# Two heads by two query blocks a step in the attention of a hybrid decoder block, with tokens ordered by residue

**Profile.** The page is one execution under the profiler, slowest core; times in us unless marked ns, Lnnn a source line. Parts: engine busy times, 40 slices in busy tenths (PEclk is TensorE's granted clock), DMA queues, the critical chain, the costliest instruction groups (busy, mean ns, idle before and its releaser), DMA issues. The chain is left out here.

```text
span 685.2 us, 10781 instructions; the slowest of 8 cores (676.8 to 685.2 us)
## 1 busy us (share of the span) xinstructions
PE 631.0 (92%) x4003; PEld 536.9 (78%) x4003; DVE 468.0 (68%) x1047; ACT 326.5 (48%) x629; POOL 17.7 (3%) x25
## 2 busy tenths in 40 slices
PE   4999998998999999998998759879999999999993
PEld 4886887887887777887874348669999999999782
DVE  4899965968954888356853647659877786875313
ACT  5784312433344422323653773448665665664332
POOL 1000300000000000201000000000000000000000
PEclk9999999999999999999999769979999999999997
DMA  7863253512466232683834569346555565550001
GB/s 210 235 195 92 71 153 126 169 57 88 149 173 170 78 93 78 145 214 105 273 33 52 200 186 288 133 133 253 220 220 220 201 240 197 206 187 33 0 1 62
DMA packets 49656, 101.69 MB, mean 148 GB/s; under 512 B 16261, under 2 KB 22981, under 8 KB 46452
## 3 DMA queue, kind: packets, MB, share of 16 engines
q1 hardware_dynamic: 49604, 101.00, 47.7%
HBM read 92.03 MB, written 10.76 MB: 150 GB/s over the span
## 5 line engine op out<-in xcount | busy, mean ns | idle before, releaser
L92 PE MATMUL ffn_bank<-tail_x_hi,tail_up_hi 128*128 128x258 f32 x352 | 100.5, 286 | 1.4 <-PEq L63 1.4
L94 PE MATMUL ffn_bank<-tail_x_hi,tail_up_lo 128*128 128x258 f32 x352 | 100.3, 285 | 0.0
L93 PE MATMUL ffn_bank<-tail_x_lo,tail_up_hi 128*128 128x258 f32 x352 | 100.1, 284 | 0.0
L971 ACT CAST proj_x_hi<-proj_x_raw 128x512 fp32r<-128x512 f32 (+1 forms) x72 | 43.5, 605 | 105.3 <-DMA proj_x_raw<-in_x_by_residue 54.7
L1113 DVE TENSOR_TENSOR proj_x_lo<-proj_x_raw,proj_x_hi 128x512 fp32r<-128x512 f32 (+1 forms) x72 | 48.5, 674 | 58.5 <-ACT proj_x_hi L971 42.2
L92 PE MATMUL proj_bank<-proj_x_hi,proj_w_hi 128*128 128x512 f32 (+1 forms) x160 | 62.4, 390 | 8.8 <-DVE proj_x_lo L1113 8.8
L2100 DVE TENSOR_TENSOR tail_up_lo<-tail_up_lo_raw,tail_up_hi 128x2048 fp32r<-128x2048 f32 x22 | 50.4, 2290 | 28.6 <-ACT tail_up_hi L2096 28.6
L92 PEld LDWEIGHTS ffn_bank<-tail_x_hi,tail_up_hi 128*128 128x128 f32 x352 | 67.7, 192 | 2.5 <-issue 1.7
L93 PEld LDWEIGHTS ffn_bank<-tail_x_lo,tail_up_hi 128*128 128x128 f32 x352 | 68.0, 193 | 0.7
L94 PEld LDWEIGHTS ffn_bank<-tail_x_hi,tail_up_lo 128*128 128x128 f32 x352 | 67.5, 192 | 0.0
L94 PE MATMUL proj_bank<-proj_x_hi,proj_w_lo 128*128 128x512 f32 (+1 forms) x160 | 59.6, 372 | 0.0
(11 more groups left out here) (362 smaller groups left out, 1457.7 us busy)
## 6 DMA issues: line engine op xcount, KB each, us to landing
tail_up_lo_raw<-in_ffn_w_up SPq DMA_DIRECT2D x22, 1024.0 KB, 6.9
ffn_down_lo_raw<-in_ffn_w_down SPq DMA_DIRECT2D x22, 512.0 KB, 3.5
proj_x_raw<-in_x_by_residue SPq DMA_DIRECT2D x32, 256.0 KB, 2.8
proj_x_raw<-in_x_by_token SPq DMA_DIRECT2D x32, 256.0 KB, 3.1
proj_w_raw<-in_w_in SPq DMA_DIRECT2D x24, 256.0 KB, 3.8
value_rows<-proj_v_rows SPq DMA_DIRECT2D x16, 256.0 KB, 4.2
att_v_far<-value_rows SPq DMA_DIRECT2D x1, 4096.0 KB
whole_w_out<-in_w_out SPq DMA_DIRECT2D x8, 512.0 KB, 9.1
```

The costliest lines, as they stand in the source:

```text
L92: pe.matmul(out, left[0], right[0], start=first, stop=False)
L93: pe.matmul(out, left[0], right[1], start=False, stop=False)
L94: return pe.matmul(out, left[1], right[0], start=False, stop=last)
L971: nc.scalar.copy(x_hi[:, slot, 0:width], x_raw[:, slot, 0:width]).then_inc(x_hi_ready, 1)
```

**Old kernel.**

- time, median of 3 runs: 686.71 us (685.03 to 687.32)
- span of the profiled execution: 685.2 us (cores from 676.8 us)
- busy: PE, PEld, DVE, ACT, POOL: 631.0, 536.9, 468.0, 326.5, 17.7 us
- mean granted TensorE clock, slowest core: 0.964
- DMA: 49,656 packets, 101.69 MB; 16,261 packets under 512 B
- 330 to 440 us alone: 11,357 packets, 18.76 MB; 7,394 under 512 B
- branch results stored: 24 transfers of 66.0 KB, 5.0 us each to landing

**Computes.**

```python
HEAD_DIM = 64
N_ATTN_HEADS = 8
DILATED_BRANCHES = ((128, 1), (512, 4), (2048, 16))   # (window, dilation)
ATTN_BLOCK = 128
...
def dilated_branch(q, k, v, rel_bias, window, dil):
    """Causal dilated window attention: query t sees t, t-dil, ..., t-window."""
    ...
    s = jnp.einsum('brcqhd,brckhd->brchqk', qb, kw).astype(jnp.float32) * (Dh ** -0.5)
    s = s + jnp.transpose(bias, (2, 0, 1))
    s = jnp.where(valid, s, NEG_INF)
    m = jnp.max(s, axis=-1, keepdims=True)
    e = jnp.exp(s - m)
    den = jnp.sum(e, axis=-1)
    o = jnp.einsum('brchqk,brckhd->brcqhd', e, vw.astype(jnp.float32))
    o = o / jnp.swapaxes(den, -1, -2)[..., None]
    lse = jnp.swapaxes(m[..., 0] + jnp.log(den), -1, -2)
...
def dilated_attention(q, k, v, rel_bias):
    """LongNet mixture: branch outputs weighted by their softmax denominators."""
    ...
    wts = jax.nn.softmax(jnp.stack(lses), axis=0)
    o = jnp.sum(wts[..., None] * jnp.stack(outs), axis=0)
...
    # one layer: attention, spatial gating (SGU) and an S5 state-space layer share one input projection
    z = rms_norm(h, norm_attn_g[i]) @ w_in[i]
    ...
    mix = jnp.concatenate([rms_scale(y_attn), rms_scale(y_sgu), rms_scale(y_ssm)], axis=-1) * branch_norm_g[i]
    h = h + mix @ w_out[i]
    h = h + conv_ffn(rms_norm(h, norm_ffn_g[i]), ...)
    gate = jax.nn.sigmoid(rms_norm(h, norm_ple_g[i]) @ ple_w_gate[i])
    h = h + gate * (p[i] @ ple_w_proj[i])
```

**Patch.** A step of the near and middle branches now takes two heads by two query blocks (or two residues): four score matmuls on 64 rows and 64 columns of the array each, two reductions, two exponentials, four transposes in one bank, one copy of 512 columns, eight value matmuls of 65 columns, and one copy of the result. Far and halo units go two to a step. Queries are no longer spread into block diagonals for the near branch. Keys, biases and values are ordered by residue modulo 16, so all branches read runs of contiguous keys; near and middle biases are loaded raw and reordered on VectorE, one row of biases per head. Values are stored with a column of ones for each head, so the value matmul also gives the denominator; the accumulation in the exponential and its copies go. Attention's first score waits for the reordered and masked biases, and the middle values load after that. Results of the near and middle branches leave in longer pieces. The output weights for the gating and state-space rows are asked for after the near steps and split from step 13 on.

```diff
-                if VALUES <= sweep < KEYS:
-                    source = x_by_residue[sweep - VALUES, k]
+                if sweep == FIRST:
+                    source = x_last[k]
                 else:
-                    source = x_by_token[keys_of(max(sweep, KEYS)), k][:, BANK - width:]
+                    source = x_by_residue[(sweep - VALUES) % GROUPS_OF_TOKENS, k]
...
+            def store_norms(g):
+                sp.wait_ge(rstd_ready, VALUES + g + 1)
+                part = slice(g * TILES, (g + 1) * TILES)
+                sp.dma_start(norms.rearrange("(r m) -> m r", r=RESIDUES)[:, part], rstd[:, part], allow_slow_non_contiguous=True).then_inc(norms_stored[g], DMA)
...
+            sp.wait_ge(ahead.masked, 1)
+            ahead.load_mid_values(sp)
...
+            nc.gpsimd.memset(v_rows.rearrange("p t (h c) -> p t h c", c=VROW)[:, :, :, 0:1], 1.0).then_inc(ones_column_set, 1)
...
-                nc.scalar.activation(v_rows[:, t], bank[t][:, :], ACT.Copy, scale=rstd[:, r:r + 1]).then_inc(v_copied, 1)
+                nc.scalar.activation(v_rows[:, t].rearrange("p (h c) -> p h c", c=VROW)[:, :, 1:], bank[t].rearrange("p (h c) -> p h c", c=HEAD),
+                                     ACT.Copy, scale=rstd[:, r:r + 1]).then_inc(v_copied, 1)
...
-                if QUERIES_AT <= s < QUERIES_AT + 2:
-                    if s == QUERIES_AT:
-                        dve.wait_ge(ahead.cleared, 2)
-                    ahead.spread_near(s - QUERIES_AT)
-                    ahead.spread_mid(s - QUERIES_AT)
+                if s == QUERIES_AT:
+                    dve.wait_ge(y_ready, Q)
+                    ahead.spread_mid()
+                if s == PLAIN_AT:
+                    dve.wait_ge(ahead.loaded, ahead.loads * DMA)
+                    ahead.order_plain()
                 if s == MASKS_AT:
-                    dve.wait_ge(ahead.mask_loaded, DMA)
-                    dve.wait_ge(ahead.loaded, ahead.loads * DMA)
-                    for i in range(2):
-                        ahead.add_mask(i, masks)
+                    dve.wait_ge(ahead.mask_loaded, 2 * DMA)
+                    ahead.add_mask(0, masks)
                 if s == MASKS_AT + 1:
+                    ahead.add_mask(1, masks)
+                if s == MASKS_AT + 2:
...
+        self.near_bias = late.put("near_bias", [P, HEADS, NEAR_KEYS])
+        self.q_mid = late.put("q_mid", [P, PAIRS, MID, QB])
+        raw = Shelf(keep, LATE_AT + BLOCKS * 2 * VALS * 4 + LINE, LATE_AT + 2 * BLOCKS * 2 * VALS * 4)
+        self.near_raw, self.mid_raw = (raw.put(n, [P, HEADS, NEAR_KEYS]) for n in ("near_raw", "mid_raw"))
+        self.halo_near_raw, self.halo_mid_raw = (raw.put(n, [P, NEAR_KEYS]) for n in ("halo_near_raw", "halo_mid_raw"))
...
+    def near_rows(self, first, i):
+
+        per = 16 // 2
+        return self.values[first:first + NEAR_KEYS].rearrange("(m r) d -> r m d", r=16)[i * per:(i + 1) * per]
+
+    def mid_rows(self, first, i, r, n):
+
+        return self.values[first:first + 4 * NEAR_KEYS].rearrange("(m i r) d -> i m r d", i=4, r=4)[i, :, r:r + n]
...
+    def order_plain(self):
+        self.nc.vector.tensor_copy(self.near_bias.rearrange("p h (r m) -> p h r m", m=NEAR_M), self.near_raw.rearrange("p h (m r) -> p h r m", m=NEAR_M))
...
+        def near_keys(p, first):
+            m = first // 16
+            return keys[:, p].rearrange("d (r m) -> d r m", m=PER_RES)[:, :, m:m + NEAR_M]
+
+        def mid_keys(p, r, first):
+            m = first // 16
+            return keys[:, p].rearrange("d (i r m) -> d i r m", r=MID, m=PER_RES)[:, :, r, m:m + MID_M]
+
+        def half(tile, e):
+            return tile[e * HEAD:(e + 1) * HEAD]
+
+        for two in range(BLOCKS // 2):
+            blocks = range(2 * two, 2 * two + 2)
             for p in range(PAIRS):
-                first = T - OWN - P + blk * QB
-                unit("pair", P, [q_near[:, p, blk]], [keys[:, p, first:first + NEAR_KEYS]], (near_masked[:, blk, p] if blk < 2 else near_bias[:, p]),
-                     [(HALF_KEYS, v_near[:, blk, i, p * P:(p + 1) * P]) for i in range(2)])
-        for r in range(MID):
+                add_step("pair", NEAR_AT + two * PAIRS + p, [
+                    ([(half(queries, e)[:, p, HALO + blk * QB:HALO + (blk + 1) * QB], half(near_keys(p, OWN_AT - P + blk * QB), e)) for blk in blocks],
+                     (ahead.near_bias if two else ahead.near_masked)[:, 2 * p + e],
+                     [(HALF_KEYS, [v_near[:, blk, i, (2 * p + e) * VROW:(2 * p + e + 1) * VROW] for blk in blocks]) for i in range(2)]) for e in range(2)])
+        for two in range(MID // 2):
+            residues = range(2 * two, 2 * two + 2)
             for p in range(PAIRS):
-                unit("pair", P, [q_mid[:, p, r]], [keys[:, p, T - OWN - MID * P + r::MID]], mid_bias[:, p],
-                     [(HALF_KEYS, v_mid[:, i, r, p * P:(p + 1) * P]) for i in range(2)])
...
+        for two in range(FAR // 2):
+            add_step("tiled", FAR_AT + 2 * two, [tiled([q_far[:, p, r] for p in range(PAIRS)], [keys[:, p, r * PER_RES:(r + 1) * PER_RES] for p in range(PAIRS)],
+                                                       ahead.far_bias[:, :], [(P, v_far[:, r, :])]) for r in range(2 * two, 2 * two + 2)])
...
+        TURN, WEIGH = 2, 3
...
+        SPLIT_FROM = NEAR_STEPS + WEIGH + 2
...
+            for two in range(BLOCKS // 2):
+                sp.wait_ge(summed_copied, PAIRS * (two + 1))
+                sp.dma_start(own[0, two * P:(two + 1) * P].rearrange("t h d -> t (h d)"),
+                             part[:, NEAR_AT + two * PAIRS:NEAR_AT + (two + 1) * PAIRS].rearrange("p s e d -> p (s e d)")).then_inc(stored, DMA)
+            late.load_weights(sp, late.KC - late.SIDE, late.KC)
+            for two in range(MID // 2):
+                sp.wait_ge(summed_copied, NEAR_STEPS + PAIRS * (two + 1))
+                for b in range(2):
+                    sp.dma_start(own[1].rearrange("(q r) h d -> r q (h d)", r=MID)[2 * two + b],
+                                 part[b * QB:(b + 1) * QB, MID_AT + two * PAIRS:MID_AT + (two + 1) * PAIRS].rearrange("p s e d -> p (s e d)")).then_inc(stored, DMA)
+            late.load_rows(sp)
+            late.load_weights(sp, 0, late.KC - late.SIDE)
...
             def score(n):
-                kind, rows, left, right, bias, pieces = units[n]
+                kind, slot, units = steps[n]
                 if n == 0:
-                    pe.wait_ge(ahead.loaded, ahead.loads * DMA)
-                if n == HALO_FIRST:
+                    pe.wait_ge(ahead.masked, 1)
+                if n == HALO_STEP:
                     pe.wait_ge(spread_far, SPREADS)
-                if n >= RING:
-                    pe.wait_ge(maxed, n - RING + 1)
-                out = score_bank[n % 3][0:rows, 0:right[0].shape[1]]
-                for i in range(len(left)):
-                    if kind == "tiled":
-                        mm = pe.matmul(out[i * TILE:(i + 1) * TILE], left[i], right[i], start=True, stop=True)
-                    else:
-                        mm = pe.matmul(out, left[i], right[i], start=(i == 0), stop=(i == len(left) - 1))
+                if n >= 2:
+                    pe.wait_ge(maxed, UNITS[n - 1])
+                rows = QB if kind == "pair" else TILE
+                for b in range(len(units[0][0])):
+                    for u in range(len(units)):
+                        left, right = units[u][0][b]
+                        out = score_bank[n % 2 * 2 + u][b * rows:(b + 1) * rows, 0:width(units[u])]
+                        if len(right.shape) == 3:
+                            out = out.rearrange("q (r m) -> q r m", r=right.shape[1])
+                        mm = pe.matmul(out, left, right, start=True, stop=True)
                 mm.then_inc(scored, 1)
 
             def turn(n):
-                kind, rows, left, right, bias, pieces = units[n]
-                pe.wait_ge(exp_ready, n + 1)
-                if n >= 3:
-                    pe.wait_ge(turned_copied, n - 2)
-                at = 0
-                for i, (count, _) in enumerate(pieces):
-                    mm = pe.transpose(turn_bank[n % 3][0:count, i * P:i * P + rows], exps[0:rows, n % RING, at:at + count], ident[0:rows, 0:rows])
-                    at += count
+                kind, slot, units = steps[n]
+                pe.wait_ge(exp_ready, UNITS[n + 1])
+                if n >= 2:
+                    pe.wait_ge(turned_copied, n - 1)
+                i = 0
+                for u in range(len(units)):
+                    at = 0
+                    for count, _ in units[u][2]:
+                        mm = pe.transpose(turn_bank[n % 2][0:count, i * P:(i + 1) * P], exps[:, n % RING, u, at:at + count], ident[:, :])
+                        i, at = i + 1, at + count
                 mm.then_inc(turned, 1)
 
             def weigh(n):
-                kind, rows, left, right, bias, pieces = units[n]
+                kind, slot, units = steps[n]
```

(159 more changed lines are left out.)

329 lines of the change are left out of this document (155 added, 174 removed).

**Predicted.** TensorE was taken to set attention's pace. Terms -1 (near), -5.5 (middle), -7 (far and halo), -2.5 (side-by-side loading), -3 (output weights), +3 (ahead of attention) gave -16 us, 686.7 to 670.7 us; predicted 671, range 659 to 682.

**After the run.** The edit cost 6.6% of the run time.

The changed kernel takes 730.61 us (median; 728.32 to 733.94) against 685.87 us of the kernel before beside it: a ratio of 1.066 (1.06 to 1.072), 45 us slower. The profiled execution has a span of 726.9 us against 685.2 us. In some executions, whatever the kernel, the cores of one die run at a lower granted clock and take some per cent longer; times and ratios here leave these out, but the profiles of 4-byte and of 16-byte stores added to the kernel before (757.6 and 701.5 us) are of such executions.

A forecast was written before the change was run, and what follows sets the result against it.

The forecast's parts named there:

- the term for what lies ahead of attention: Before attention's first score: reordering biases and masking wider ones on VectorE, less the dropped spreading of queries, +3 us.
- the sum without the term ahead of it: Attention's own forecast: near -1, middle -5.5, far and halo -7, side-by-side tile loading -2.5, output weights -3 us.
- near and middle: Attention's near and middle units paired into steps: near -1 us in all, middle from 20 us to 8 steps, -5.5 us.
- small tiles that load side by side: Near and middle steps: if 64x64 tiles load weights side by side, 5 us more gained; half counted, -2.5 us.
- the wait for the output weights inside the loop: ScalarE's 8.19 us wait in the attention loop: weights asked for earlier, but queued behind far values, -3 us.
- the rest of far and halo: Attention's far and halo units: contiguous keys, copies and waits shared by two units; far -6 us, halo -1 us.
- TensorE's weight loads bind: Near and middle steps: if weight loads set the pace, about 1.9 us a near step and 1.8 us a middle step.
- VectorE does: Near and middle steps: with side-by-side tile loads VectorE binds, two reductions and a doubled copy, about 1.5 us a step.
- ScalarE's part: Attention: denominators from the column of ones relieve ScalarE, which isn't limiting, so 0 us.
- The rival in which 28 small matmuls issue one by one: Attention's pair steps: 0.135 us a matmul, 3.8 us a step, 60 us against 36, ending at 703 us; slower had 0.05.
- The tail: What comes after attention: follows the shift of attention's end, with no term of its own in the sum.

**Why the prediction was wrong.**

- The main cause of the 45 us is four small stores ahead of attention, not attention. The change stores the input norms group by group, 512 pieces of 4 bytes each, neighbouring pieces coming from different partitions. Each store took 15 to 34 us to land, against 3.8 us for the one store of the kernel before, and the input chunks behind it came late, so that ScalarE waited up to 24.3 us for one. With the same norms in 16-byte pieces the changed kernel took 1.0087 times the time before instead of 1.066 times, and attention began at 351 us instead of 391 us (321 us before). Put into the kernel before on their own, such stores took it from 683 to 687 us up to 742 and 750 us (a ratio of 1.0888). The same four stores with their 4-byte pieces 64 bytes apart left it at 688.3 and 692.2 us, beside 688.2 to 692.1 us without them.
- The step that failed is the term for what lies ahead of attention. The prediction counted +3 us there, for reordering and masking biases on VectorE, and nothing for transfers. It was +70 us: 40 us by the norm stores, and 30 us by the rest. The arithmetic itself was sized about right: reordering and masking took VectorE 8.7 us instead of 4.0, and spreading the queries 1.1 us instead of 3.7. So it looked at the arithmetic that the change moved and passed over its transfers, although the diff shows the store of norms marked as slow and not contiguous. With attention 26.5 us shorter and the tail 2 us shorter, the span grew by 42 us.
- Of the other 30 us, 3 us had gathered by the load of norms for the third group of keys, with the norms in 16-byte pieces. The bias loads are 384 KB each instead of 192 KB for the near and middle branches, and stand at 276 us instead of 214 us. Behind them ScalarE was without inputs for 17.3 us (4.3 us before), and the next load of norms came another 11 us late. Which of the two, bytes or place, costs that isn't shown. The near values followed 3.6 us later again. The last 13 us lie at the end of the stage, where the state-space output was stored behind 1.6 MB of middle values, which themselves wait for masked biases; a mask over 1,536 reordered columns takes 2.87 us, against 0.95 us for 768 columns in order before. TensorE stood idle for 14.3 us ahead of the first score, and for 2.7 to 4.1 us with the output stored first. With that output stored first, biases in portions and norms in 16-byte pieces, attention began 14 us earlier, at 337 us, and the kernel took 0.9941 times the time before. Stored first on its own, in the kernel with the 4-byte norms, it brought that start only 6 us forward and no gain in time that could be told. The 16 us that remain weren't taken apart further.
- Attention was foreseen in its direction, and under-rated. From the first reduction to the last copy it fell from 73.2 to 46.7 us, -26.5 us where the sum without the term ahead of it had -19 us. By part: near and middle -2.3 and -7.7 us (foreseen -1 and -5.5, and -2.5 for both from small tiles that load side by side), the wait for the output weights inside the loop 8.19 to 0.37 us (-3), and the rest of far and halo -8.7 us (-7). The largest miss in it is the wait: weights asked for after the near steps no longer kept ScalarE waiting. That depends on what is still loading when attention starts: with the state-space output stored ahead of the middle values ScalarE waited 3.8 to 4.6 us for them.
- The prediction gave a near or middle step 1.8 to 1.9 us if TensorE's weight loads bind, and 1.5 us if VectorE does, and took the middle; it put ScalarE's part at nothing, as not limiting. A step takes 1.67 us, but not for either reason as stated. VectorE works 1.24 us in it (its copy of 512 columns takes 0.68 us, not twice 0.42) and waits 0.43 us for the scores, so it doesn't bind. Weight loads are busy 0.68 of the time, against 0.87 in the near units before, and wait 0.28 us a step for the exponentials. ScalarE works without a pause from 400 to 414 us: two exponentials 0.80 us, the result copy 0.27 us and a copy of queries for the far branch 0.63 us, 1.70 us in all, which overlap slightly. That points to ScalarE as what sets the pace there. No run takes the copy of queries out of the loop, so it stays a reading of the profile. In far steps without such extra work VectorE and ScalarE both wait, for TensorE's scores in the end.
- The rival in which 28 small matmuls issue one by one, 3.8 us a step and 703 us in all, would have given the right sign for a wrong reason: a step took 1.67 us. The forecast range of 659 to 682 us did not hold the changed kernel; with norms in 16-byte pieces, the state-space output stored first and biases in portions it came to the upper edge.
- The tail did follow the shift, as foreseen: what comes behind attention took 291 us before and 289 us after.

**What to carry to other kernels.**

When a change reorders data for a compute loop, price every transfer that makes the new order, by its pieces and where neighbouring pieces of different partitions land, and ask what queues behind it; four stores of 2 KB cost 40 us here, where the loop gained 26.5. Let a partition write 64 bytes side by side, which cost nothing measurable here, or 16 (0.9%), and permute in the engine's access pattern when the row is read. That isn't free either: 16 reads of the row took 1.06 us each instead of 0.68, some 6 us of VectorE's time in all; what of that reached the end wasn't measured. A loop started earlier against the same loads waits for them inside: look for its data before counting the start as gain.

**What the runs showed of the hardware.**

Four stores of 512 pieces each cost nothing measurable with pieces of 64 bytes (ratio 0.9996) or with pieces of 4 bytes 64 bytes apart, and about 60 us with pieces of 4 bytes side by side; they landed in 5.4, 5.8 and 19.8 us (medians). So it is neither the number nor the size of the pieces by itself, but small pieces lying side by side. At what distance between 4 and 64 bytes the cost goes, and why, no run shows.

The same score matmul of 128 by 128 weights and 192 columns of 4-byte numbers took 512 ns a record with every fourth key read and 328 ns with keys in a run, both as medians in the kernel before, whose granted clock was 1.00 from 330 to 357 us.

The Trainium skill says in "DMA: Bandwidth & Descriptors", in the section "Specifications", that 512 B is the least transfer for the full rate and that the DMA does a read-modify-write below it. These runs agree so far as small pieces side by side are dear. Pieces of 64 bytes, and of 4 bytes far apart, are below 512 B as well and cost no time here; whether they were read and modified no run shows. In the same page of the Trainium skill, the "Rules for kernel authors" say that a last dimension that isn't contiguous becomes one descriptor per element; the trace agrees, for the four 4-byte stores raised the packets from 49,656 to 51,768, which is 2,048 pieces and 64 more. Pieces of 64 bytes, each a run of its own, raised them by as many.
